# Adaptive-norm modulation: all of layer 0's columns in the first phase, only layer 1's in the sample index phase

## What was changed

The first phase computes all twelve slabs of layer 0, in a hardware loop of three turns of four slabs on every engine. The index phase computes only the twelve slabs of layer 1. There the bias row is now the first matmul of a slab, into column group 0, and a piece of its own, so a slab has five pieces; in the marks stretch a piece is taken after every fourth matmul. In the final combine the add of EPS moves from VectorE to GpSimd, by the helper `norm_rstd`, with a drain between its two operations.

```diff
 phase_modulation
-        NOW = 6
...
-                for n in range(NOW):
-
-                    sp.wait_ge(slab_used, n + 1)
-                    sp.dma_start(slab[n % 4], w[:, :, n * 512:n * 512 + 512]).then_inc(slab_in[n % 4], 16)
+                with sp.Fori(0, 3) as j:
+                    for u in range(4):
+
+                        sp.wait_ge(slab_used, j * 4 + u + 1)
+                        sp.dma_start(slab[u], w[:, :, bass.ds((j * 4 + u) * 512, 512)]).then_inc(slab_in[u], 16)
...
-                dve.tensor_scalar(bias[:, D:2 * D], bias[:, D:2 * D], 1.0, None, ALU.add).then_inc(bias_done, 1)
-                dve.wait_ge(bias_done, 1)
+                for chunk in (1, 4):
+                    dve.tensor_scalar(bias[:, chunk * D:(chunk + 1) * D], bias[:, chunk * D:(chunk + 1) * D],
+                                      1.0, None, ALU.add).then_inc(bias_done, 1)
+                dve.wait_ge(bias_done, 2)
...
+                with pe.Fori(0, 3) as j:
+                    for u in range(4):
+                        pe.wait_ge(slab_in[u], (j + 1) * 16)
+
+                        pe.wait_ge(summed, j * 4 + u + 1)
+                        for k in range(KC):
+                            last = pe.matmul(ps[0:R, u % 2, :], condT[:, k, :], slab[u][:, k, :], start=(k == 0), stop=(k == KC - 1))
+                        last.then_inc(slab_used, 1)
 phase_sample_index
-        NMOD = 18
+        NMOD = 12
...
-                for chunk in (1, 4, 7):
+                for chunk in (1, 4):
...
+                        pe.matmul(ps_mod[0:32, n % 2, :], one[:, :], bias[:, n * 512:(n + 1) * 512], start=True, stop=False)
+                        yield
                         for k in range(KC):
                             group = slice(k % 3 * 32, k % 3 * 32 + 32)
                             last = pe.matmul(ps_mod[group, n % 2, :], cond[:, k, :], slab[:, n % SLABS, k, :],
-                                             start=(k < 3), stop=(k >= KC - 2), tile_position=(0, k % 3 * 32))
+                                             start=(0 < k < 3), stop=(k >= KC - 3), tile_position=(0, k % 3 * 32))
                             if k == KC - 1:
-                                last = pe.matmul(ps_mod[64:96, n % 2, :], one[:, :], bias[:, n * 512:(n + 1) * 512],
-                                                 start=False, stop=True, tile_position=(0, 64))
                                 last.then_inc(slab_used, 1)
...
-                    if c % 3 == 2:
+                    if c % 4 == 3:
                         next(part, None)
 phase_combine
                 def norm(t, b, rows):
-                    pool.wait_ge(offset, t + 1)
-                    pool.tensor_tensor(rs[0:rows, b:b + 1], rs[0:rows, b:b + 1], T["power"][0:rows, 0:1], ALU.pow).then_inc(rstd, 1)
+                    pool.wait_ge(squared, t + 1)
+                    norm_rstd(pool, link, rs[0:rows, b:b + 1], ss[0:rows, b:b + 1], T["power"][0:rows]).then_inc(rstd, 1)
...
-                def mean(t, b, rows):
-                    dve.wait_ge(squared, t + 1)
-                    dve.tensor_scalar(rs[0:rows, b:b + 1], ss[0:rows, b:b + 1], EPS, None, ALU.add).then_inc(offset, 1)
```

More of the change, by code:

```diff
@@ L190, in _ @@
                 act.activation(cond_tanh[:, :], cond[:, :], ACT.Tanh, scale=0.5).then_inc(tanh_done, 1)
[L191 to L196, removed]
+                with act.Fori(0, 3) as j:
+                    for u in range(4):
+                        n = j * 4 + u
+                        act.wait_ge(summed, 2 + n + 1)
+                        act.dma_start(T["mods"][0, bass.ds(n, 1)].rearrange("a r d -> r a d"),
+                                      res[:, u % 2:u % 2 + 1, :]).then_inc(res_out[u % 2], 16)
+                act.wait_ge(res_out[0], 6 * 16)
+                act.wait_ge(res_out[1], 6 * 16)
             @block.vector
@@ L207, in _ @@
                 dve.wait_ge(bias_in, 16)
-                dve.tensor_scalar(bias[:, D:2 * D], bias[:, D:2 * D], 1.0, None, ALU.add).then_inc(bias_done, 1)
-                dve.wait_ge(bias_done, 1)
[L210 to L215, removed]
+                for chunk in (1, 4):
+                    dve.tensor_scalar(bias[:, chunk * D:(chunk + 1) * D], bias[:, chunk * D:(chunk + 1) * D],
+                                      1.0, None, ALU.add).then_inc(bias_done, 1)
+                dve.wait_ge(bias_done, 2)
+                with dve.Fori(0, 3) as j:
+                    for u in range(4):
+                        n = j * 4 + u
+                        dve.wait_ge(slab_used, 4 + n + 1)
+                        dve.wait_ge(res_out[u % 2], (j * 2 + u // 2) * 16)
+                        dve.tensor_tensor(res[:, u % 2], ps[0:R, u % 2, :], bias[:, bass.ds(n * 512, 512)],
+                                          ALU.add).then_inc(summed, 1)
             @block.tensor
@@ L1138, in phase_sample_index @@
         cand = sb("cand", [P, 1], I32)
-        bias = sb("bias", [1, NMOD * 512])
+        bias = sb("bias", [1, 6 * D])
         one = sb("one", [1, 32])
@@ L1159, in phase_sample_index @@
         res_out = [sem("res_out0"), sem("res_out1")]
-        w_mod = [T["ada_w"][l].rearrange("(k p) n -> p k n", p=P) for l in range(2)]
-        def chunk_of(n):
-            return (0, n + 6) if n < 6 else (1, n - 6)
+        w_mod = T["ada_w"][1].rearrange("(k p) n -> p k n", p=P)
         keys = T["cache_kidx"].rearrange("a t d -> (a t d)").rearrange("(r x) -> r x", x=TP * IDIM)
@@ L1179, in _ @@
                 sp.dma_start(all_pages[:, :, :], T["page_table"].rearrange("b (o j) -> o b j", o=1).broadcast_to([P, NS, NPAGE])).then_inc(in_, 16)
-                sp.dma_start(bias[:, 0:3 * D], T["ada_b"][0:1, 3 * D:6 * D]).then_inc(bias_in, 16)
-                sp.dma_start(bias[:, 3 * D:9 * D], T["ada_b"][1:2, :]).then_inc(bias_in, 16)
+                sp.dma_start(bias[:, :], T["ada_b"][1:2, :]).then_inc(bias_in, 16)
                 sp.wait_ge(kis_in[1], 16)
@@ L1185, in _ @@
                         sp.wait_ge(slab_used, n - SLABS + 1)
-                    l, c = chunk_of(n)
-                    sp.dma_start(slab[:, n % SLABS], w_mod[l][:, :, c * 512:c * 512 + 512]).then_inc(slab_in[n % SLABS], 16)
+                    sp.dma_start(slab[:, n % SLABS], w_mod[:, :, n * 512:n * 512 + 512]).then_inc(slab_in[n % SLABS], 16)
             @block.gpsimd
@@ L1217, in _ @@
                 pool.memset(values[:, :], 0.0).then_inc(consts, 1)
-                pool.wait_ge(bias_in, 32)
-                for chunk in (1, 4, 7):
+                pool.wait_ge(bias_in, 16)
+                for chunk in (1, 4):
                     pool.tensor_scalar(bias[:, chunk * D:(chunk + 1) * D], bias[:, chunk * D:(chunk + 1) * D],
@@ L1236, in keep_modulation @@
                     act.wait_ge(res_ready, n + 1)
-                    l, c = chunk_of(n)
-                    act.dma_start(T["mods"][l, c:c + 1].rearrange("a r d -> r a d"), res[:, n % 2:n % 2 + 1, :]).then_inc(res_out[n % 2], 16)
+                    act.dma_start(T["mods"][1, n:n + 1].rearrange("a r d -> r a d"), res[:, n % 2:n % 2 + 1, :]).then_inc(res_out[n % 2], 16)
                 for n in range(NMOD):
@@ L1386, in modulation @@
                         if n == 0:
-                            pe.wait_ge(bias_done, 4)
+                            pe.wait_ge(bias_done, 3)
                             pe.wait_ge(cond_ready, 2)
@@ L2226, in phase_combine @@
         rs = sb("rs", [P, DEEP])
-        (mod_in, added, weighed, squared, offset, rstd, done, spare) = (sem(n) for n in (
-            "mod_in", "added", "weighed", "squared", "offset", "rstd", "done", "spare"))
+        (mod_in, added, weighed, squared, rstd, done, spare) = (sem(n) for n in (
+            "mod_in", "added", "weighed", "squared", "rstd", "done", "spare"))
         x_in = [sem(f"x_in{b}") for b in range(DEEP)]
@@ L2271, in _, with link @@
             def _(pool):
+                def link(_):
+                    pool.drain()
                 def fetch(t, b, rows):
@@ L2325, in _ @@
                     dve.scalar_tensor_tensor(z[0:rows, b], y[0:rows, b, 1, :], share[0:rows, t:t + 1, 1], y[0:rows, b, 0, :], ALU.mult, ALU.add)
-                    if final and t:
-                        mean(*tiles[t - 1])
                     dve.drain()
@@ L2334, in _ @@
                 if final:
-                    mean(*tiles[NT])
                     norm(*tiles[NT])
```

## What the kernel has to compute

```python
def adaln(c, w, b):
    return jnp.split(jax.nn.silu(c) @ w + b, 6, axis=-1)
...
sh1p, sc1p, g1p, sh2p, sc2p, g2p = adaln(c_prompt, ada_w[l], ada_b[l])   # l = 0, 1
hp = modulate(xp, norm_mix_g[l], sh1p, sc1p)
...
y_prompt = rmsnorm(xp, norm_final_g)
```

## Baseline

| | us |
|---|---|
| median of three runs | 6061.17 (6049.73 to 6063.81) |
| the profiled execution's own time, and its span | 6049.73, 6048.1 |
| first phase, first slab matmul to last sum | 12.29 to 56.83 |
| DMA moved, 10 to 60 us | 381 to 420 GB/s, busy share 0.91 to 1.05 |
| DMA moved, 60 to 80 us | 138 to 160 GB/s |
| granted TensorE clock, 20 to 50 us, then 60 to 80 us | 1.00, then 0.50 |
| bisection rounds | 2928.0 to 2980.0 |
| marks stretch | 2985.6 to 3048.3 |
| final combine, one tile on VectorE | 5.10, of which 0.14 is the small add of EPS |

### Its profile

One profiled execution on the slowest core, in us unless ns is written; L12 is line 12 of the kernel. 1 busy time (PEld: TensorE's weight loads), 2 busy tenths in 40 slices (PEclk: granted clock), 3 DMA queues, 4 the chain that ended last, 5 costly groups with the idle time before them and its releaser, 6 DMA issues. The chain is left out here.

```text
span 6048.1 us, 54926 instructions
## 1 busy us (share of the span) xinstructions
PE 4662.3 (77%) x15891; PEld 2431.8 (40%) x15892; DVE 2246.5 (37%) x5097; ACT 1832.3 (30%) x3178; POOL 648.6 (11%) x782
## 2 busy tenths in 40 slices
PE   7999355668788998888754899908878887469991
PEld 2444122223333333333334444406655665444440
DVE  1111464444465545652424111144443442331115
ACT  1111124556666654222111122212222221212223
POOL 0111210000100100011121100020000000201003
PEclk8999577789999999999875899958989896579996
DMA  5111100000000000000736677670000000336886
GB/s 180 54 53 40 51 20 13 13 12 6 13 7 13 13 13 13 13 18 15 284 104 229 244 278 275 219 294 28 21 21 35 28 14 12 120 139 240 295 294 258
DMA packets 153250, 603.58 MB, mean 100 GB/s; under 512 B 24576, under 2 KB 27008, under 8 KB 134121
## 3 DMA queue, kind: packets, MB, share of 16 engines
q1 hardware_dynamic: 97948, 407.30, 18.9%
q0 software_dynamic: 34208, 119.30, 5.5%
q10 hardware_dynamic: 20928, 75.00, 3.1%
HBM read 466.98 MB, written 134.61 MB: 99 GB/s over the span
## 5 line engine op out<-in xcount | busy, mean ns | idle before, releaser
L2190 PE MATMUL experts_ps_gu<-w_sb,experts_xT 128*128 x1504 | 676.8, 604 | 37.0 <-DMA w_sb<-moe_w_in 32.1
L989 PE MATMUL attend_po<-attend_PT,V 128*128 128x512 f32 x1088 | 569.9, 649 | 9.0 <-ACT attend_total L734 9.0
L761 ACT ACTIVATE attend_passed<-attend_score,attend_cand 128x1024 bf16<-128x1024 f32 (+8 forms) x279 | 439.3, 1575 | 349.5 <-DVE attend_cand L861 328.5
L2711 PE MATMUL recurrent_psAB<-recurrent_hT,rec_w_in_sb 128*128 128x256 f32 (+1 forms) x2304 | 534.7, 391 | 10.6 <-ACT recurrent_hT L2506 10.6
L461 PE MATMUL project_pj<-project_w,project_hT 128*128 128x512 f32 (+2 forms) x1360 | 508.0, 531 | 6.6 <-ACT project_proj L377 5.5
L2711 PEld LDWEIGHTS recurrent_psAB<-recurrent_hT,rec_w_in_sb 128*128 128x128 f32 x2304 | 462.7, 215 | 76.5 <-issue 11.7
L999 PE MATMUL attend_aux<-attend_hide,attend_identb 128*128 128x512 bf16 (+3 forms) x640 | 242.6, 382 | 292.1 <-DVE attend_mx L804 242.0
L804 DVE TENSOR_REDUCE attend_mx<-attend_aux 128x1 f32<-128x512 f32 (+3 forms) x640 | 364.6, 605 | 276.3 <-PE attend_aux L1000 268.8
L2190 PEld LDWEIGHTS experts_ps_gu<-w_sb,experts_xT 128*128 128x128 f32 x1504 | 283.7, 194 | 365.1 <-issue 365.1
L724 ACT ACTIVATE attend_PT<-attend_big 128x512 f32<-128x512 f32 x544 | 292.5, 589 | 368.1 <-PE attend_big L978 367.5
L2180 PE MATMUL experts_ps_y<-w_sb,experts_midT 128*128 x752 | 344.0, 601 | 11.4 <-issue 11.4
(11 more groups left out here) (465 smaller groups left out, 5757.6 us busy)
## 6 DMA issues: line engine op xcount, KB each, us to landing
w_sb<-moe_w_in SPq DMA_DIRECT2D x64, 2048.0 KB, 11.4
w_sb<-moe_w_in SPq DMA_DIRECT2D x64, 1024.0 KB, 8.4
yb_scratch<-experts_y ACTq DMA_DIRECT2D x94, 512.0 KB, 8.4
index_slab<-ada_w_in SPq DMA_DIRECT2D x18, 2048.0 KB, 9.2
route_x<-xa_scratch SPq DMA_DIRECT2D x32, 512.0 KB, 4.6
hs_scratch<-route_h ACTq DMA_DIRECT2D x32, 512.0 KB, 4.8
yb_scratch<-route_blank SPq DMA_DIRECT2D x32, 512.0 KB, 13.0
combine_x<-xa_scratch SPq DMA_DIRECT2D x32, 512.0 KB, 8.7
```

Of the source, the lines that this page charges most:

```text
L761: act.activation(passed[:, 0:L[m]], score[:, m % 2, 0:L[m]], ACT.Sign, bias=threshold, accum_out=balance[:, :]).then_inc(balanced, 1)
L989: pe.matmul(po[:, n % 2, :], V1[:, b, n, :], PT[:, g % 4, :], start=(b == 0), stop=(b == S[i] // NKV - 1)).then_inc(pv_done, 1)
L2190: last = pe.matmul(ps_gu[:, u, :], xT[:, u, k, :], w1[:, bass.ds(slot, 1), k, :].rearrange("p a n -> p (a n)"), start=(k == 0), stop=(k == ...
L2711: last = pe.matmul(psAB[:, c % 2, part, 0:W], w_in[:, k, part * D + c * P:part * D + (c + 1) * P], hT[:, k, 0:W], start=(k == 0), stop=(k ...
```

## A guess before measuring

The prediction took TensorE to bound the first phase and VectorE's chain the bisection rounds without a bias matmul. Its terms, +34 - 7.5 - 20 - 1.3, summed to +5 us, giving 6066 us, range 6048 to 6084.

## Measured

Change in run time: +1.3%.

The kernel after takes 6138.19 us, median of four runs (6133.54 to 6142.34), against 6057.71 us before in the same comparison: 1.0131 of before, 95% interval 1.0118 to 1.0143. It is slower by 80 us, far outside the predicted range.

The account below looks back on a forecast made before the run.

Parts of the forecast that it names:

- the final combine: Final combine: VectorE loses an add of 0.14 us in each of 17 tiles, -1.3 us; GpSimd has time to spare.
- the give-back: Hand-over from first phase to first projection matmul: 7 us less, as the DMA queue is nearly drained with twelve slabs.
- six slabs in front: First phase, bounded by TensorE: six more slabs add 41 us, +34 after the 7 us that come back.
- the index phase: Bisection and marks together: fewer slabs and cheaper bias rounds there save time, -7.5 and -20 us.
- Marks: Marks stretch of the index phase: 4.9 slabs fewer at 4 to 4.6 us each, -20 us.
- Bisection: Bisection in the index phase: eight rounds with the bias matmul fall from 2.26 to 1.32 us, -7.5 us.
- strongest way to be slower: First phase gives nothing back, loops add some us, marks save only 12 us: about +22, 6083 us; slower had chance 0.16.

## Afterwards

### Why the prediction was wrong

The prediction was 6066 us and no change that matters; the kernel after takes 6138 us, 1.3% more than before. One step failed in kind, and it carries some 62 of the 72 us between forecast and measurement; two terms were mis-sized by a few us each.

**The step that failed: the final combine.** The prediction held that VectorE loses a small add on each of 17 tiles, for -1.3 us, and that GpSimd takes it "with time to spare". It priced the moved instruction and not the drain that came with it. GpSimd issues two gathers for a later tile just before it normalises the next, and the drain between its add and its power does not end until the gather has landed. In the trace of after, the power starts at 6012.18 and 6022.18, 0.19 us behind the landing of that gather (ScalarE starts on the landed tile at 6011.99 and 6021.99), and 7.02 and 5.57 us after the add ended. On the first tile, where no gather was in flight, the gap is 0.81 us. The gather, its landing, the power and the next gather become one serial chain of about 10 us a tile where VectorE's own work sets 5.10, and VectorE's wait for GpSimd's power grows from 0.7 to 61.0 us. The main cause of the measured outcome is this drain: the kernel after with a semaphore in its place takes 6076.38 us, 62 us less, and the kernel before with one drain added and nothing else takes 6118.08 us against 6059.93, 58 us more.

The Trainium skill's "Perfetto Trace Analysis", section "DMA Instruction — SWDGE (GPSIMD)", says that the profiler's end of a GpSimd DMA is when the last DSP has finished generating descriptors, not when the data has moved. The trace agrees that the end of the record is far from the landing: the second gather's record ends at 6004.80, and ScalarE starts on its data at 6011.99. By that page the descriptors were written before the 7 us in between, so the drain was waiting for the transfer and not for them. The size of the gather bears this out once in each trace: behind the last pair, of 8 rows in place of 128, the power starts 1.49 us after the add in the kernel after, and 2.11 us behind the second gather's record in the kernel before with a drain added.

**The trace of before had the price of the drain.** The same helper with the same drain runs on GpSimd in the projection phase of before, behind its stores. GpSimd's timeline there, first with nothing in flight, then behind six stores:

```profile
77.19 0.19 POOL L238 TENSOR_TENSOR project_rs<-project_ss,power 128x1 f32<-128x1 f32 x1 [10.80 <-ACT project_hT L350]
77.53 0.56 POOL L239 TENSOR_TENSOR project_rs<-project_rs,power 128x1 f32<-128x1 f32 x1
```

```profile
278.26 1.72 POOL L332 DMA_DIRECT2D qs_scratch<-project_proj  x3
279.99 0.20 POOL L238 TENSOR_TENSOR project_rs<-project_ss,power 128x1 f32<-128x1 f32 x1
282.64 0.56 POOL L239 TENSOR_TENSOR project_rs<-project_rs,power 128x1 f32<-128x1 f32 x1 [2.45 <-issue]
```

Between the same two instructions pass 0.15 us in the one case and 2.45 us in the other. TensorE bounds that phase, so it costs nothing there. The prediction didn't use it. The next question is how long a gather takes to land, and in the final combine of before it was 7.1 us from issue (median), where GpSimd idled only 1.7 us a tile ahead of the power.

**Right in kind, the give-back half the size: six slabs in front cost what they keep TensorE busy, less a few us.** Forecast +34: 41 for the matmuls, less 7 because the DMA queue is drained at the hand-over. The trace of after has the last sum 41.4 us later and the first projection matmul 37.6 us later, so the hand-over gave back 3.8 and not 7. The kernel with only this part of the change took 6100.67 us, +41 with an interval from 33 to 53, and its trace has the first projection matmul 36.8 us later. The direction of the give-back was right, its size about half. Of the 3.8 us, 2.8 lie between the last sum and the next phase's first load (6.7 us before, 3.9 after) and 1.0 between that load and the product with the norm weights: 11.8 us before (62.87 to 74.71) and 10.8 after (101.52 to 112.31), where most of the stretch is the issuing of loads one by one and a landing.

**Right in sum, partly by luck: the index phase gives back 27 us (forecast 27.5).** The kernel with both halves of the slab move and the old final combine took 6073.89 us, 27 us less than the one with the front half alone; but the two stretches that the forecast names account for 22 of them, and the other 5 are within the noise of the two medians. Marks: forecast -20, measured 60.5 to 42.1 us, -18. The forecast counts 10.5 slabs there in the kernel before; the program leaves only 10 (71 pieces and the last addition, less 32 done in the rounds), so 4.4 slabs fewer and not 4.9, at 4.1 us each, inside the forecast's 4 to 4.6. Bisection: forecast -7.5, measured 51.9 to 47.9, -4 (the trace of before has 50.1). The mechanism was as predicted: a round with the bias matmul falls to 1.32 us, VectorE's own chain. But it held only at full clock. In the traces of the two kernels that differ only in the index phase, the rounds between 2970 and 2990 us ran at a mean granted clock of 0.68 and 0.83 of 2.4 GHz, a mix of the two levels, where the old order had 0.95 and 1.00. At half clock (1.2 GHz) six slab matmuls last 1.91 us in place of 1.06, and the round 2.15 in place of 1.32. A third trace with the old pieces, of the kernel with the drain alone, has 0.71 early in its bisection and 1.00 in the 10 us behind it; all three with the new pieces that were looked at have 0.81 to 0.85 in that second stretch. TensorE's records are nearly back to back in both orders (9.64 to 10.00 us busy of each 10). What it did before the clock fell again at 2979.5 in the trace of after were a bias piece and a slab piece at full clock, each behind a total. So the order of the pieces may bear on how long the clock stays down; no run isolates it, and why it would is open.

The Trainium skill's "TensorE: Matmul & The Clock Gate" gives the two levels as 1.2 and 2.4 GHz; the matmul times here, near double at the lower level, agree.

**The sum without the drain.** Slab move: +41 - 27 = +14 us measured (ratio 1.0024, 1.0014 to 1.0034, so 8 to 21 us), forecast +6.5. That alone would most likely have been within 0.3% of before, as forecast, and inside the range, though the interval reaches a little past 0.3%. For the add taken off VectorE the forecast was -1.3 us. With the semaphore in place of the drain, 12 of the 15 steps from one 128-row power to the next take 4.86 to 5.04 us in place of 5.10, but three take 5.2 to 5.8, and all 15 come to 76.3 us against 76.5 in the kernel with the old final combine: 0.2 us. The prediction's strongest way to be slower, a front that gives nothing back and marks that save only 12 us, did not occur; the way that did occur is not in it.

What stays open: the stall of about 10 us in the sample attention phase of the trace of after is in no other trace of the study, and its cause isn't known.

### What to carry to other kernels

A drain on an engine that also issues DMAs, as GpSimd does here, is priced by what that engine has in flight, not by the instructions around it. Where one operation only has to wait for the one before it, a semaphore on that one operation does it: here the power starts 0.26 to 0.42 us after the add's start on the first fourteen tiles, in place of 5.8 to 7.4 on eleven tiles. When a change moves an operation by calling a helper, look up in the trace of before what the helper's other call sites wait for, "issue" waits above all, and ask whether the new place has the slack for it.

The same rule stands in the Trainium skill, "GPSIMD Engine Reference", section "Instruction dispatch", as a matter of correctness: put a wait on the producer's completion semaphore between dependent Pool instructions. These runs add that it is also much the cheaper form when gathers are in flight.

Work that fills the gaps of another engine's chain is worth less to remove than the same work costs in a place where its engine is the bound: six slabs gave 27 us in the one place and cost 41 in the other by the medians, 23 and 37 by the traces.

### What the runs showed of the hardware

- With gathers in flight, a drain on GpSimd ends when the last of them has landed: the next operation starts 0.18 to 0.20 us after ScalarE starts on that data, on 23 of 24 tiles in the two kernels with a drain. In the kernel after, GpSimd idles 4.7 to 7.0 us behind a pair of 128-row gathers and 1.49 us behind a pair of 8-row ones; in the kernel before it idles 2.45 us behind six stores. With no DMA of its own in flight it is 0.15 to 0.81 us.
- GpSimd's power, when it begins while VectorE is in the middle of an operation on 128 x 1024 or 8 x 1024, is held until that operation ends. Over the final combines of the six traces, 80 powers with no VectorE operation begun before them lasted 0.54 to 0.57 us; the other 22 lasted up to 1.60 us and ended 0.40 to 0.44 us after the VectorE operation, 16 of them in the kernel with the semaphore and 6 in the two kernels with a drain. Two lines from the kernel before with a drain added:

```profile
6102.28 1.23 DVE L2330 TENSOR_TENSOR combine_z<-combine_z,combine_gate 128x1024 f32<-128x1024 f32 x1
6102.37 1.55 POOL L2281 TENSOR_TENSOR combine_rs<-combine_rs,power 128x1 f32<-128x1 f32 x1 [2.76 <-DVE combine_rs L2314]
```

- The first of two gathers behaves likewise. Its record lasted 1.38 us before, 1.56 with the semaphore and 1.97 behind a drain, and for 128 rows it ended 0.85 to 0.88 us after the VectorE operation that ran as it began, in all six traces.
- TensorE's records are nearly back to back in both orders of the bisection's pieces, and yet the granted clock of the new one was 0.81 to 0.85 over a second stretch of 10 us, in three traces, where the old one had 1.00 in three. Why is open.
